# Differential attention: the two softmax maps combined through diagonal matrices on TensorE instead of on VectorE

**Profile.** The page is one execution under the profiler, slowest core; times in us unless marked ns, Lnnn a source line. Parts: engine busy times, 40 slices in busy tenths (PEclk is TensorE's granted clock), DMA queues, the critical chain, the costliest instruction groups (busy, mean ns, idle before and its releaser), DMA issues.

```text
span 2598.3 us, 31481 instructions
## 1 busy us (share of the span) xinstructions
PE 2516.0 (97%) x11763; PEld 2007.8 (77%) x11763; DVE 1066.7 (41%) x1875; ACT 444.2 (17%) x867; POOL 1683.6 (65%) x784
## 2 busy tenths in 40 slices
PE   6999999999999999999999999999999999999998
PEld 2676777888887778888888678787787887888886
DVE  5798656444337444111050023204665235431322
ACT  3213430000012420000011011013444100100000
POOL 2663366777876356777887554575444777777774
PEclk9999999999999999999999999999999999999999
DMA  6423224554532112222333211221111322222222
GB/s 235 139 73 119 76 98 152 180 189 167 201 101 81 41 65 89 97 97 97 105 135 109 76 57 58 72 97 66 49 57 50 129 97 89 97 97 97 95 95 85
DMA packets 72695, 267.27 MB, mean 103 GB/s; under 512 B 8080, under 2 KB 8352, under 8 KB 72096
## 3 DMA queue, kind: packets, MB, share of 16 engines
q1 hardware_dynamic: 59616, 214.98, 24.2%
q10 hardware_dynamic: 12992, 51.06, 5.7%
HBM read 261.81 MB, written 4.19 MB: 102 GB/s over the span
## 4 chain that ended last, share of the span: by engine, by line
PE 85%; DVE 9%; issue 3%; ACT 2%; DMA 1%; POOL 0%; SPq 0%; DVEq 0%; POOLq 0%; ACTq 0%
PE ps L384 24%; PE ps L385 23%; PE ps L386 23%; PE ps L581 1%; PE ps L583 1%; PE ps L582 1%; DVE big L2230 1%; DVE big L2229 1%; PE ps L1065 1%; PE ps L591 1%; DVE big L2388 1%; PE ps L429 1%; PE ps L1121 1%; DMA hbuf<-in_stream 1%; PE ps L1030 1%
## 5 line engine op out<-in xcount | busy, mean ns | idle before, releaser
L1828 POOL TENSOR_TENSOR uppers<-ring,ones 128x1024 fp32r<-128x1024 f32 x390 | 742.1, 1903 | 857.3 <-DMA ring<-in_stream 856.9
L1831 POOL TENSOR_TENSOR lowers<-ring,uppers 128x1024 fp32r<-128x1024 f32 x390 | 943.6, 2419 | 30.5
L384 PE MATMUL ps<-x_hi,uppers 128*128 128x512 f32 x1128 | 455.7, 404 | 3.2 <-DVE small L1973 3.2
L385 PE MATMUL ps<-x_lo,uppers 128*128 128x512 f32 x1128 | 441.3, 391 | 0.0
L386 PE MATMUL ps<-x_hi,lowers 128*128 128x512 f32 x1128 | 441.2, 391 | 0.0
L384 PE MATMUL ps<-h_hi,uppers 128*128 128x264 f32 (+1 forms) x832 | 287.9, 346 | 2.9 <-DVE od_lo L2586 2.3
L384 PE MATMUL ps<-hid,uppers 128*128 128x512 f32 x736 | 290.1, 394 | 0.0
L386 PE MATMUL ps<-hid,lowers 128*128 128x512 f32 x736 | 286.7, 390 | 0.0
L385 PE MATMUL ps<-hid,uppers 128*128 128x512 f32 x736 | 286.4, 389 | 0.0
L385 PE MATMUL ps<-h_lo,uppers 128*128 128x264 f32 (+1 forms) x832 | 281.2, 338 | 0.0
L386 PE MATMUL ps<-h_hi,lowers 128*128 128x264 f32 (+1 forms) x832 | 280.2, 337 | 0.0
(11 more groups left out here) (338 smaller groups left out, 3252.9 us busy)
## 6 DMA issues: line engine op xcount, KB each, us to landing
ring<-in_stream SPq DMA_DIRECT2D x390, 512.0 KB, 3.2
sq<-in_ada_late ACTq DMA_DIRECT2D x20, 512.0 KB, 3.2
rs<-in_ada_late ACTq DMA_DIRECT2D x20, 512.0 KB, 4.9
big<-in_ada_late ACTq DMA_DIRECT2D x16, 512.0 KB, 4.2
big<-in_stream SPq DMA_DIRECT2D x12, 512.0 KB, 17.1
gate<-in_ada_rest ACTq DMA_DIRECT2D x12, 512.0 KB, 3.2
big<-in_ada_rest ACTq DMA_DIRECT2D x12, 512.0 KB, 3.9
hbuf<-in_stream SPq DMA_DIRECT2D x4, 512.0 KB, 8.5
```

The source lines that it names most:

```text
L384: pe.matmul(out, upper, hi, start=start, stop=False)
L385: pe.matmul(out, upper, lo, start=False, stop=False)
L1828: pool.tensor_tensor(uppers[:, s, :], w, ones[:, 0:1].broadcast_to((P, UNIT)), ALU.mult)\
L1831: pool.tensor_tensor(lowers[:, s, :], w, uppers[:, s, :].bitcast(F32), ALU.subtract)\
```

**Old kernel.**

| what | value |
|---|---|
| median of 3 runs | 2595.59 us (2593.37 to 2600.07) |
| the profiled execution | 2600.07 us, its span in the trace 2598.3 us |
| TensorE matmul busy over the span | 2516.0 us (97%) |
| VectorE / ScalarE / GpSimd busy | 1066.7 us (41%) / 444.2 us (17%) / 1683.6 us (65%) |
| the chain that ended last, by engine | PE 85%, DVE 9%, issue 3%, ACT 2%, DMA 1% |
| the stage of the change in the trace | 1776 to 2012 us |

**Task.**

```python
def diff_attention(q, k, v, lam, subln_w, lam_init):
    ...
    def block(args):
        qblk, bi = args
        ...
        logits = (jnp.einsum('bhmqd,bhmkd->bhmqk', qblk, kt, preferred_element_type=jnp.float32) * scale
                  - slopes[:, None, None, None] * dist)
        probs = jax.nn.softmax(jnp.where(valid, logits, NEG_INF), axis=-1)
        attn = probs[:, :, 0] - lam * probs[:, :, 1]
        return jnp.einsum('bhqk,bkhv->bhqv', attn.astype(vt.dtype), vt)
    ...
    return rms_norm_2(out, subln_w) * (1.0 - lam_init)
```

**Modification.** The two maps are no longer scaled and added ahead of the transpose. ScalarE makes two diagonal 128x128 matrices in each step, the identity times the factor of each map. For each block of 128 keys TensorE multiplies map 0 with the first and map 1 with the second matrix and adds both in PSUM, which gives the combined map already transposed; the same is done for the 16 meta keys. VectorE's combination and ScalarE's scaling of the map are gone. The transposed meta keys are handled in each step (`PTm` has two buffers of 128 columns) and not once for a head: their copy and their product with the meta values run 32 times at 128 columns instead of 8 times at 512. The meta scores become two matmuls over 64 rows in place of one over 128 rows with a zero-padded copy of the meta keys (`dkm`), which is gone; the second of them waits for the first by a semaphore. `diff_front` of step n now waits for the end of the meta products of step n-2. The buffers in `xres` are laid out anew.

```diff
@@ -312,11 +312,11 @@
         DF = {"dq": RET["dq"], "dk": RET["dk"], "dv": RET["rv"], "dvm": RET["rvm"]}
         flat = xres.rearrange("p a b -> p (a b)")
         F2 = {"L": flat[:, 0:4 * SM].rearrange("p (a b c) -> p a b c", b=2, c=SM),
-              "PTm": flat[:, 6 * SM + 32:6 * SM + 32 + S],
-              "dkm": flat[:, 6 * SM + 32 + S:6 * SM + 32 + S + FH * 2 * META].rearrange("p (a b) -> p a b", b=2 * META),
-              "stat": flat[:, 4 * SM:4 * SM + 16].rearrange("p (a b) -> p a b", b=8),
+              "PTm": flat[:, 4 * SM:4 * SM + 2 * P].rearrange("p (a b) -> p a b", b=P),
+              "stat": flat[:, 4 * SM + 2 * P:4 * SM + 2 * P + 16].rearrange("p (a b) -> p a b", b=8),
               "PT": gate}
-        CV_U = flat[:, 4 * SM + 16:6 * SM + 16].rearrange("p (a b) -> p a b", b=SM)
+        DIAG = flat[:, 6 * SM + 2 * P + 16:6 * SM + 6 * P + 16].rearrange("p (a b c) -> p a b c", b=2, c=P)
+        CV_U = flat[:, 4 * SM + 2 * P + 16:6 * SM + 2 * P + 16].rearrange("p (a b) -> p a b", b=SM)
         spill = nc.dram_tensor("spill", (P, KC, S), F32).ap()
 
         uses = {}
@@ -1113,42 +1113,45 @@
                 def rows(m):
                     return slice(m * FHD, (m + 1) * FHD)
 
-                if n == 0:
-                    pe.wait_ge(sem("meta_keys"), 1)
-                pe.matmul(ps[:, 2, 0:2 * META], DF["dq"][:, hd, i * P:(i + 1) * P], F2["dkm"][:, hd, :],
-                          start=True, stop=True).then_inc(full[2], 1)
+                def meta_scores(m):
+                    return pe.matmul(ps[:, 2, m * META:(m + 1) * META], DF["dq"][rows(m), hd, i * P:(i + 1) * P],
+                                     DF["dk"][rows(m), hd, 0:META], start=True, stop=True, skip_group_check=True)
+                meta_scores(0).then_inc(sem("first_meta_scores"), 1)
                 for m in range(2):
                     mm = pe.matmul(ps[:, m, 0:(i + 1) * P], DF["dq"][rows(m), hd, i * P:(i + 1) * P],
                                    DF["dk"][rows(m), hd, META:META + (i + 1) * P], start=True, stop=True)
                 mm.then_inc(full[0], 1)
+                pe.wait_ge(sem("first_meta_scores"), n + 1)
+                meta_scores(1).then_inc(full[2], 1)
 
             def diff_transposes(n):
                 hd, i = fsteps[n]
                 claim(4, ("fpt", n))
-                if i == 0:
-                    claim(5, ("fptm", hd))
-                pe.wait_ge(sem("diff_combined"), n + 1)
-                probs = F2["L"][:, n % 2, 0, :]
-                mm = pe.transpose(ps[0:META, 5, i * P:(i + 1) * P], probs[:, 0:META], C("ident"))
-                if i == NT - 1:
-                    mm.then_inc(full[5], 1)
+                claim(5, ("fptm", n))
+                pe.wait_ge(sem("diff_diag"), n + 1)
                 for j in range(i + 1):
-                    mm = pe.transpose(ps[:, 4, j * P:(j + 1) * P], probs[:, META + j * P:META + (j + 1) * P], C("ident"))
+                    for m in range(2):
+                        mm = pe.matmul(ps[:, 4, j * P:(j + 1) * P], F2["L"][:, n % 2, m, META + j * P:META + (j + 1) * P],
+                                       DIAG[:, n % 2, m, :], start=m == 0, stop=m == 1)
                 mm.then_inc(full[4], 1)
+                for m in range(2):
+                    mm = pe.matmul(ps[0:META, 5, 0:P], F2["L"][:, n % 2, m, 0:META], DIAG[:, n % 2, m, :],
+                                   start=m == 0, stop=m == 1)
+                mm.then_inc(full[5], 1)
 
             def diff_outputs(n):
                 hd, i = fsteps[n]
                 if i == 0:
                     claim(6, ("fo", hd))
-                was_drained(pe, ("fpt", n))
+                was_drained(pe, ("fptm", n))
                 o = ps[:, 6, i * P:(i + 1) * P]
+                pe.matmul(o, DF["dvm"][0:META, hd * P:(hd + 1) * P], F2["PTm"][0:META, n % 2, :],
+                          start=True, stop=True, skip_group_check=True)
                 for j in range(i + 1):
                     mm = pe.matmul(o, DF["dv"][:, j, hd * P:(hd + 1) * P], F2["PT"][:, n % 2, j * P:(j + 1) * P],
-                                   start=i == j == 0, stop=True, skip_group_check=True)
+                                   start=False, stop=True, skip_group_check=True)
                 if i == NT - 1:
-                    was_drained(pe, ("fptm", hd))
-                    pe.matmul(ps[:, 6, :], DF["dvm"][0:META, hd * P:(hd + 1) * P], F2["PTm"][0:META, :],
-                              start=False, stop=True, skip_group_check=True).then_inc(full[6], 1)
+                    mm.then_inc(full[6], 1)
                 else:
                     mm.then_inc(sem("diff_pv"), 1)
 
@@ -1739,12 +1742,8 @@
                         act.wait_ge(sem("diff_pv"), (NT - 1) * ((n - 2) // NT) + (n - 2) % NT + 1)
                 b = ready(act, ("fpt", n))
                 drain(f(F2["PT"][:, n % 2, 0:w], ps[:, b, 0:w], ACT.Copy), b)
-                hd = n // NT
-                if n % NT == NT - 1:
-                    if hd:
-                        ready(act, ("fo", hd - 1))
-                    b = ready(act, ("fptm", hd))
-                    drain(f(F2["PTm"][0:META, :], ps[0:META, b, :], ACT.Copy), b)
+                b = ready(act, ("fptm", n))
+                drain(f(F2["PTm"][0:META, n % 2, :], ps[0:META, b, 0:P], ACT.Copy), b)
 
             def diff_square(hd):
                 b = ready(act, ("fo", hd))
@@ -1761,11 +1760,11 @@
                 link(f(rs[:, hd % 2, :], ps[:, b, :], ACT.Ln, scale=1.0 / P, bias=eps_col))
                 f(ps[:, b, :], rs[:, hd % 2, :], ACT.Exp, scale=-0.5).then_inc(sem("fo_rs"), 1)
 
-            def diff_scale(n):
-                w = META + (n % NT + 1) * P
-                probs = F2["L"][:, n % 2, 0, 0:w]
+            def diff_diag(n):
+                st = F2["stat"][:, n % 2, :]
                 act.wait_ge(sem("diff_sums"), n + 1)
-                f(probs, probs, ACT.Copy, scale=F2["stat"][:, n % 2, 4:5]).then_inc(sem("diff_scaled"), 1)
+                f(DIAG[:, n % 2, 0, :], C("ident"), ACT.Copy, scale=st[:, 4:5])
+                f(DIAG[:, n % 2, 1, :], C("ident"), ACT.Copy, scale=st[:, 6:7]).then_inc(sem("diff_diag"), 1)
             NF = FH * NT
 
             def conv_copy(t, what):
@@ -1780,7 +1779,7 @@
                     f(cv[:, t, :], CV_U[:, t % 2, META - 2:SM - 2], ACT.Copy, scale=V("conv", t)).then_inc(sem("conv_tap"), 1)
             for n in range(DIFF_STEPS):
                 if 1 <= n <= NF:
-                    diff_scale(n - 1)
+                    diff_diag(n - 1)
                 if n < NF:
                     diff_exp(n)
                 for piece in conv_pieces(n):
@@ -2539,18 +2538,13 @@
             link(stt(neg_lam, small[:, 7:8], -LAM_INIT, small[:, 6:7], ALU.add, ALU.subtract))
 
             dve.wait_ge(sem("x_spilled"), 16)
-            link(dve.memset(F2["dkm"], 0.0))
-            for m in range(2):
-                rows = slice(m * FHD, (m + 1) * FHD)
-                ins = dve.tensor_copy(F2["dkm"][rows, :, m * META:(m + 1) * META], DF["dk"][rows, :, 0:META])
-            ins.then_inc(sem("meta_keys"), 1)
 
             def diff_front(n):
                 hd, i = n // NT, n % NT
                 w = (i + 1) * P
                 slope = float(2.0 ** (-8.0 / FH * (hd + 1.0)))
                 if n >= 2:
-                    ready(dve, ("fpt", n - 2))
+                    ready(dve, ("fptm", n - 2))
                 ready(dve, ("fs", n))
                 ready(dve, ("fsm", n))
                 L, st = F2["L"][:, n % 2, :, :], F2["stat"][:, n % 2, :]
@@ -2570,13 +2564,6 @@
                 dve.wait_ge(sem("diff_exp"), n + 1)
                 link(dve.reciprocal(st[:, 4:6], st[:, 2:4]))
                 ts(st[:, 6:7], st[:, 5:6], neg_lam, None, ALU.mult).then_inc(sem("diff_sums"), 1)
-
-            def diff_combine(n):
-                w = META + (n % NT + 1) * P
-                L = F2["L"][:, n % 2, :, :]
-                dve.wait_ge(sem("diff_scaled"), n + 1)
-                stt(L[:, 0, 0:w], L[:, 1, 0:w], F2["stat"][:, n % 2, 6:7], L[:, 0, 0:w], ALU.mult, ALU.add)\
-                    .then_inc(sem("diff_combined"), 1)
 
             def diff_norm(hd):
                 dve.wait_ge(sem("fo_rs"), hd + 1)
@@ -2610,8 +2597,6 @@
                     diff_back(n - 1)
                 if n < NF:
                     diff_front(n)
-                if 1 <= n <= NF:
-                    diff_combine(n - 1)
                 for piece in conv_pieces(n):
                     conv_part(*piece)
                 hd, i = (n - 3) // NT, (n - 3) % NT
```

**Outcome.** Change in run time: +1.5%.

The changed kernel takes 2638.59 us (median of 4 runs, 2637.45 to 2640.22) against 2596.49 us for the kernel before (4 runs): 42.1 us slower, a ratio of 1.0154 with a 95% interval of 1.0141 to 1.0169, which is 37 to 44 us.

A forecast was written before the change was run, and what follows sets the result against it. The prediction took TensorE to bound the stage: about 41 us of added work, less 11 us returned through its waits and clock, net +30 us, giving 2626 us, 8 times in 10 between 2612 and 2639 us.

The forecast's parts named there:

- The step that named TensorE as the bound: In the stage of the change, TensorE sets the pace, busy 222.28 of 236 us, so work added there counts almost whole.
- The record's price: On TensorE, each record of 128 moving columns costs 0.11 us from start to start, taken from output products and transposes.
- the step that multiplied it by the number of records: On TensorE, 240 more records for the 128-key blocks cost 26 us and 96 more for the meta keys 10.5 us.
- The meta output product keeps its total of columns: 0: On TensorE, the product with the meta values adds 0 us, as its total of columns stays the same.
- The meta scores, forecast at 4.5 us: On TensorE, meta scores go from 64 to 128 records at 0.05 to 0.11 us each, adding about 4.5 us.
- the 11 us forecast: In the stage, 11 us come back from TensorE's waits (4.8 and 6.7 us) and the granted clock (2 to 4 us).
- some 19 us: VectorE loses the 32 combinations, median 0.69 us each, some 19 us in all.
- The reason given for the return: With VectorE's combinations gone, TensorE's waits for the combination, 4.8 us, and the score buffers, 6.7 us, should mostly go.
- The way to a faster kernel: Product pairs into one bank overlap, adding 14 us; idle time and clock return 17 us: about 2592 us; faster, chance 0.04.

**Why the prediction was right in its direction and low in its size.**

The prediction gave 2626 us, a range of 2612 to 2639 us and a chance of 0.93 for slower. The kernel takes 2638.59 us: slower, and only just within the range; the loss forecast was 30 us and the measured one is 42.1 us (37 to 44).

- **The main cause.** The change moves the combination of the two maps from VectorE, busy for 149.6 us of the stage's 244.9 us, to TensorE, which had 13.7 us left. Over the stage, from its first convolution matmul to the first matmul that reads the normalised attention output, TensorE's busy time rose from 231.1 to 279.3 us, by 48.1 us, while its idle time gave back only 11.9 us, so the stage took 281.1 us. Leaving out the products of the second map, with every wait, copy and diagonal matrix kept, made the kernel about 26 us faster; handling the meta keys as before, with the block products kept, made it about 20 us faster and left it 0.75% slower than the kernel before. The step that named TensorE as the bound was right.
- **The record's price was right, its use was not.** The step that took 0.11 us for each record of 128 columns held for every further record of a group: halving the products saved 0.11 us for each of 224 records. What failed is the step that multiplied it by the number of records and added nothing for a group. The block products for one head and one block of queries together cost some 0.2 us more than their records, as 4 records took 0.64 us and 16 took 1.98 us, and the two meta products some 0.1 us more, as their 4 records took 0.54 us. So the blocks added 32.3 us (9.0 to 41.3) where 26 were forecast, and the meta transposes 13.7 us (3.6 to 17.3) where 10.5 were. Part of this price lies where one group follows another: with the meta keys handled as before, the same block products took 38.5 us and not 41.3.
- **"The meta output product keeps its total of columns: 0".** This step failed in the same way. The columns stayed the same, but 8 products of 512 columns became 32 of 128, and their time went from 8.4 to 13.2 us: one of 512 columns took 1.05 us, and one of 128 took 0.41 us, not a quarter of 1.05.
- **The meta scores, forecast at 4.5 us, cost nothing.** Scores and meta scores together went from 32.3 to 31.7 us with 64 more records. In the timeline of one step of the changed kernel a record of the meta scores started at 1914.26 us and one of the scores, also over 64 rows, at 1914.28 us, and they took 0.28 and 0.59 us: the two ran side by side. The Trainium skill, "TensorE: Matmul & The Clock Gate", section "The mechanism", says that tiles of the array in different row groups overlap; the trace agrees.
- **What came back was more than the 11 us forecast.** Idle time gave 11.9 us, and the convolution, whose 984 records are the same, shrank by 4.0 us. The 32 combinations on VectorE took 26.8 us in the trace before, not some 19 us; the sum was worked out from TensorE's waits and not from this. The reason given for the return, that VectorE's lighter load ends both waits of TensorE, was half right. Taking away VectorE's combination alone made the kernel before 8 us faster and ended the wait for the combination (4.8 to 0.4 us), but not the wait for the score buffers (6.7 and 6.9 us). That second wait went in the changed kernel (1.2 us). It also fell, to 3.1 us, where only TensorE's work was increased, by products in place of transposes, and VectorE kept all of its own: there 18.7 us of added work made the stage 9.4 us longer.
- **The sum.** With the convolution's gain counted as a return, the work added was 48.1 + 4.0 = 52.1 us and not 41, and 11.9 + 4.0 = 15.9 us came back and not 11. The first error, 11 us, is larger than the second, 5 us, and the stage came out at +36.2 us. The medians of the whole kernel differ by 42.1 us; the profiled execution of the kernel before was the slowest of its runs, 3.6 us above their median, so the spans of the two traces differ by less, 37.3 us.
- **The way to a faster kernel** was that pairs of products into one bank overlap at a third of the price. They did not: a record cost 0.11 us also with both maps in one bank.

**What to carry to other kernels.**

Before work is moved to TensorE, look at the stage and not at the whole: where TensorE is busy 94% of a stage, relief elsewhere can return at most its idle time there, here 13.7 us, plus what a lower clock had cost, and what is added is paid less what returns in this way: here 52.1 us of added work made the stage 36.2 us longer. An f32 transpose is one record and an f32 product two, so scaling and adding two maps by diagonal products puts four records in the place of one; turning the transposes alone into products cost 12.7 us for 112 of them. The Trainium skill, "Perfetto Trace Analysis", section "Transposes", advises the transpose for logical transposes over a standard matmul, and that run agrees. Price small matmuls by group as well as by column: four products of 128 columns in place of one of 512 took 1.65 us and not 1.05.

**What the runs showed of the hardware that was not expected.**

**A fixed price of a group of small matmuls.** Ahead of the product with the meta values the weight load stood idle for 0.2 us in nearly each step, without a semaphore that the profile shows (weight-load waits of the changed kernel):

```profile
PEld ps L1148 <- issue: 6.5, 31, 0.2
```

Within a group that is not so. In the next rows, the weight loads of one step of the changed kernel, the 12 loads of block products took 1.42 us, though a single load takes 0.19 us (L384 in the same step): they started 0.11 us apart, like their matmuls, and overlapped:

```profile
1905.35 1.42 PEld L1134 LDWEIGHTS ps<-xres 128*128 128x128 f32 x12
1906.89 0.33 PEld L1138 LDWEIGHTS ps<-xres 128*16 128x16 f32 x4
1907.43 0.29 PEld L1148 LDWEIGHTS ps<-xres,big 16*128 16x128 f32 x2 [0.21 <-issue]
1907.84 0.74 PEld L1151 LDWEIGHTS ps<-gate,big 128*128 128x128 f32 x6
1908.50 0.19 PEld L384 LDWEIGHTS ps<-h_hi,uppers 128*128 128x128 f32 x1
```

The loads stop for a moment at every border of this step: 0.12 us ahead of L1138 (1906.77 to 1906.89), 0.21 us ahead of L1148 and 0.12 us ahead of L1151. The Trainium skill, "TensorE: Matmul & The Clock Gate", section "Step-by-step: what each phase is for", ties an early weight load to row groups that do not conflict or to a background buffer. The change from 128 to 16 rows is not the whole cause, as the weights of L1134 and of L1138 both have 128 rows; which difference between the groups is, stays open, as no run here took them apart.

**The granted clock fell at some of the gaps.** In the kernel before, TensorE's clock went down four times in the stage, near 1780, 1820, 1882 and 1991 us, each time close to idle time of TensorE of 1.0 to 2.6 us. Another stretch with 1.9 us of idle time, from 1848 us, came without a fall (windows of the stage; the second number is TensorE's busy time, PEclk stands behind POOL):

```profile
1776.00:1780.00 4.00, 2.96 (x23) 2.35 (x22) 1.82 (x16) 1.59 (x6) 3.92 (x2) 0.96 0.00 0
1780.00:1784.00 4.00, 4.00 (x23) 3.96 (x24) 1.38 (x8) 1.37 (x5) 0.13 (x1) 0.62 0.00 0
...
1848.00:1852.00 4.00, 2.14 (x18) 1.73 (x17) 3.88 (x14) 2.18 (x5) 3.21 (x2) 1.00 0.00 0
1852.00:1856.00 4.00, 4.00 (x36) 3.96 (x34) 2.22 (x14) 1.95 (x6) 0.00 (x0) 1.00 0.01 4
...
1988.00:1992.00 4.00, 1.45 (x12) 1.27 (x11) 3.63 (x14) 2.45 (x6) 3.02 (x2) 0.91 0.00 0
1992.00:1996.00 4.00, 4.00 (x25) 4.00 (x24) 0.93 (x2) 1.11 (x2) 0.00 (x0) 0.66 0.01 4
```

After the falls a convolution matmul of 264 columns started every 0.22 us instead of every 0.12 us: the lower of the two levels, 1.2 and 2.4 GHz. After the change the stage has a granted clock of 1.00 throughout; the convolution's 4.0 us fit that, since its records are the same.
